# Attention by pairs of heads, transposes by a scaled identity, and rotation, convolution and Fourier mixing in one stage

**Profiler page.** The page is one execution under the profiler, slowest core; times in us unless marked ns, Lnnn a source line. Parts: engine busy times, 40 slices in busy tenths (PEclk is TensorE's granted clock), DMA queues, the critical chain, the costliest instruction groups (busy, mean ns, idle before and its releaser), DMA issues. The chain is left out here.

```text
span 3158.6 us, 45217 instructions
## 1 busy us (share of the span) xinstructions
PE 2706.6 (86%) x19702; PEld 1655.9 (52%) x19702; DVE 1372.4 (43%) x2586; ACT 483.9 (15%) x1170; POOL 43.0 (1%) x67
## 2 busy tenths in 40 slices
PE   6988999999987999987979889879978787756665
PEld 3456844446756888735543333245448686423322
DVE  1764488542473776686431111131476763100001
ACT  1013200000212000233221011020051301100000
POOL 0000000000000000001000000000000000000000
PEclk8989999999998999998979999999999899888878
DMA  8430245442241676120219999991110006699998
GB/s 341 186 133 1 76 191 198 175 160 107 107 187 67 240 273 248 71 88 3 81 38 428 428 428 428 428 367 37 42 35 28 2 33 264 282 428 427 427 427 341
DMA packets 66356, 651.32 MB, mean 206 GB/s; under 512 B 14704, under 2 KB 25584, under 8 KB 26480
## 3 DMA queue, kind: packets, MB, share of 16 engines
q1 hardware_dynamic: 66160, 648.43, 50.8%
HBM read 644.08 MB, written 4.33 MB: 205 GB/s over the span
## 5 line engine op out<-in xcount | busy, mean ns | idle before, releaser
L369 PE MATMUL ps<-HT,ring 128*128 128x256 f32 (+1 forms) x3024 | 902.8, 459 | 27.6 <-DMA ring<-in_w_in 9.8
L369 PEld LDWEIGHTS ps<-HT,ring 128*128 128x128 f32 x3024 | 573.2, 192 | 332.0 <-issue 270.1
L1879 PE MATMUL ps<-ring,arena 128*32 128x256 f32 (+1 forms) x2976 | 371.4, 502 | 108.9 <-DMA ring<-in_moe_w 106.2
L442 DVE SCALAR_TENSOR_TENSOR acc<-ring,sil,acc 128x512 f32<-128x512 f32 x616 | 411.7, 744 | 0.0
L369 PE MATMUL ps<-arena,ring 128*128 128x256 f32 (+3 forms) x1232 | 373.7, 464 | 3.2 <-PEq L644 2.0
L1879 PEld LDWEIGHTS ps<-ring,arena 128*32 128x32 f32 (+1 forms) x2976 | 140.8, 130 | 317.0 <-issue 197.5
L369 PEld LDWEIGHTS ps<-arena,ring 128*128 128x128 f32 (+2 forms) x1232 | 230.1, 188 | 139.3 <-issue 119.2
L890 DVE SCALAR_TENSOR_TENSOR XT<-ps,modcols,XT 128x256 f32<-128x256 f32 x148 | 66.6, 481 | 365.1 <-PE ps L369 229.0
L1900 PE MATMUL ps<-ring,arena 128*32 128x256 f32 x960 | 84.7, 513 | 65.1 <-DMA ring<-in_moe_w 65.1
L1900 PE MATMUL ps<-ring,conv 128*64 128x512 f32 x512 | 116.0, 596 | 26.5 <-DMA ring<-in_moe_w 25.9
L369 PE MATMUL ps<-ring,HT 128*128 128x512 f32 (+1 forms) x288 | 105.1, 523 | 0.0
(11 more groups left out here) (355 smaller groups left out, 2620.0 us busy)
## 6 DMA issues: line engine op xcount, KB each, us to landing
ring<-in_moe_w SPq DMA_DIRECT2D x186, 2048.0 KB, 25.6
ring<-in_w_mod SPq DMA_DIRECT2D x24, 2048.0 KB, 8.0
ring<-in_ada_w SPq DMA_DIRECT2D x24, 2048.0 KB, 7.9
ring<-in_w_up SPq DMA_DIRECT2D x16, 2048.0 KB, 12.3
ring<-in_w_down SPq DMA_DIRECT2D x16, 2048.0 KB, 12.3
ring<-in_w_in SPq DMA_DIRECT2D x10, 2048.0 KB, 10.2
ring<-in_od_w_in SPq DMA_DIRECT2D x6, 2048.0 KB, 25.6
arena<-in_moe_w SPq DMA_DIRECT2D x10, 1024.0 KB, 8.1
```

What stands on the lines that cost most here:

```text
L369: last = nc.tensor.matmul(bank_of(job, j), lhsT, rhs, start=n == 0, stop=n == len(terms) - 1)
L442: ins = nc.vector.scalar_tensor_tensor(out=acc, in0=weights[:, k, :], scalar=s, in1=acc, op0=ALU.mult, op1=ALU.add)
L1879: last = nc.tensor.matmul(K.ps[M * j:M * j + M, 2 * (e % 2) + i, 0:FW], xs[:, e // 4 % 2, e % 4, 4 * h + k, :], weights((m, e, h), k, slic ...
```

**Old kernel.**

| what | value |
|---|---|
| median of three runs | 3164.6 us (3155.89 to 3168.26) |
| profiled execution, its span | 3160.49 us, 3158.6 us |
| busy over the span: TensorE, VectorE, ScalarE, GpSimd | 2706.6, 1372.4, 483.9, 43.0 us |
| rotation, convolution and Fourier mixing, layer 0 and layer 1 | 188.7 to 212.0 us and 913.9 to 930.7 us |
| differential attention, layer 0: window 212 to 272 us | TensorE busy 44.7 us, VectorE 39.8, clock 0.80, DMA 1 GB/s |
| differential attention, layer 1: window 930 to 966 us | TensorE 24.3 us, VectorE 23.8, clock 0.91, DMA 1 GB/s |
| MLA attention | from 1472.8 to 1543.8 us |
| neighbourhood attention: window 2303 to 2352 us | TensorE 45.0 us, VectorE 37.4, clock 0.97, DMA 55 GB/s |
| VectorE in differential attention, 512 keys, mean of one | maximum 0.685 us, scaling pass 0.486, weighted sum 0.751; the copy of the output 0.283, reciprocal 0.156, weight 0.159 |
| VectorE in neighbourhood attention, mean of one | copy of half the scores 0.424 us, bias 0.414, maximum 0.686, scaling pass 0.486, copy of the output 0.285 |

**Computes.**

```python
def diff_attention(q, k, v, lam):            # first block, both layers, 4 heads of two 64-wide halves
    s = jnp.einsum('bqhpd,bkhpd->bhpqk', q, k).astype(jnp.float32) * (ATT_HEAD_DIM ** -0.5)
    p = jax.nn.softmax(s, axis=-1)
    a = p[:, :, 0] - lam * p[:, :, 1]
    return jnp.einsum('bhqk,bkhe->bqhe', a.astype(v.dtype), v)
# beside it: q, k = axial_rope(...); short_conv(u, gb, gc, w, b); fourier_mix(f) = real(fftn(f, axes=(1, 3)))

def dense_attention(q, k, v):                # second block, layer 0 ("MLA"), 8 heads: q, k 96 wide, v 64 wide
    s = jnp.einsum('bqhd,bkhd->bhqk', q, k).astype(jnp.float32) * q.shape[-1] ** -0.5
    return jnp.einsum('bhqk,bkhd->bqhd', jax.nn.softmax(s, -1), v)

# neighbourhood_attention (second block, layer 1), 8 heads, 64 wide:
    s_loc = einsum(q_row, k_win) * scale + bias      # 64 of the latent keys, here as a masked bias over all 256
    s_ctx = einsum(q_row, k_ctx) * scale             # 256 context keys
    p = softmax(concatenate([s_loc, s_ctx]))
    o = p_loc @ v_win + p_ctx @ v_ctx
```

**Change tried.**

`attention_stage` is replaced by two functions. In both, VectorE no longer scales the probabilities: it scales the identity by the reciprocal sums (128 by 128), and TensorE multiplies the unscaled exponentials by it in place of the transpose. In the differential one the weight of the second pass is multiplied by the first pass's sum, the value product of a turn comes ahead of the transposes, and VectorE copies the output ahead of the maxima. In the paired one, for MLA and neighbourhood attention, a turn is two heads: each has two banks of scores and one of transposes, the two heads' value products go to the two halves of the partitions of one bank, and one copy of 128 partitions takes both out. The position bias is added in PSUM, and the zero-padded copy q2 of the queries is gone. `rope_conv_fourier_stage` takes the place of two stages: it rotates through four banks, makes the Fourier products in the other four, and keeps the rotated terms and the transforms in separate buffers.

```diff
-def attention_stage(K, units, work, passes, name="attention", also=()):
...
+def differential_attention_stage(K, units, work, name):
+    nc, U = K.nc, len(units)
+    nb = 3
+    E = work[:, 0:3072].rearrange("p (u s n) -> p u s n", u=nb, s=2)
+    AT = work[:, 3072:4096].rearrange("p (u k q) -> p u k q", u=2, k=4)
+    scaled_ident = K.acc.rearrange("p v (d q) -> p (v d) q", q=P)
+    stat = K.small[:, 0:24].rearrange("p (u s c) -> p u s c", u=4, s=2)
+    def scores(i, s):
+        return 2 * (i % nb) + s
+    with K.block(name) as block:
+        @block.tensor
+        def _(pe):
+            for i in range(U + 3):
+                if i < U:
+                    u = units[i]
+                    if i >= nb:
+                        pe.wait_ge(*K.at("exps_done", 2 * (i - nb + 1)))
+                    for s in range(2):
+                        last = nc.tensor.matmul(K.ps[:, scores(i, s), 0:u["k"].shape[-1]], u["q"][s], u["k"][64 * s:64 * s + 64], start=True, stop=True)
+                    last.then_inc(*K.inc("scores_done"))
+                if i >= 3:
+                    j = i - 3
+                    u = units[j]
+                    pe.wait_ge(*K.at("probsT_done", j + 1))
+                    if j:
+                        pe.wait_ge(*K.at("out_kept", j))
+                    for c, v in enumerate(u["v"]):
+                        last = nc.tensor.matmul(K.ps[:, 7, 0:P], v, AT[:, j % 2, c, :], start=c == 0, stop=c == len(u["v"]) - 1)
+                    last.then_inc(*K.inc("values_done"))
+                if 2 <= i <= U + 1:
+                    j = i - 2
+                    pe.wait_ge(*K.at("probs_done", 2 * (j + 1)))
+                    if j:
+                        pe.wait_ge(*K.at("probsT_done", j))
+                    for c in range(len(units[j]["v"])):
+                        last = nc.tensor.matmul(K.ps[:, 6, c * P:(c + 1) * P], E[:, j % nb, 0, c * P:(c + 1) * P], scaled_ident[:, j % 4],
+                                                start=True, stop=True)
+                    last.then_inc(*K.inc("transposed"))
+        @block.scalar
+        def _(act):
+            for i in range(U + 2):
+                if i < U:
+                    u, b = units[i], i % nb
+                    n = u["k"].shape[-1]
+                    act.wait_ge(*K.at("max_done", i + 1))
+                    if i >= nb:
+                        act.wait_ge(*K.at("transposed", i - nb + 1))
+                    for s in range(2):
+                        nc.scalar.activation(E[:, b, s, 0:n], K.ps[:, scores(i, s), 0:n], ACT.Exp, bias=stat[:, i % 4, s, 0:1],
+                                             accum_out=stat[:, i % 4, s, 1:2]).then_inc(*K.inc("exps_done"))
+                if i >= 2:
+                    j = i - 2
+                    act.wait_ge(*K.at("transposed", j + 1))
+                    if j >= 2:
+                        act.wait_ge(*K.at("values_done", j - 1))
+                    n = P * len(units[j]["v"])
+                    nc.scalar.activation(AT[:, j % 2].rearrange("p k q -> p (k q)")[:, 0:n], K.ps[:, 6, 0:n], ACT.Copy).then_inc(*K.inc("probsT_done"))
+        @block.vector
+        def _(dve):
+            for i in range(U + 4):
+                if i >= 4:
+                    j = i - 4
+                    dve.wait_ge(*K.at("values_done", j + 1))
+                    nc.vector.tensor_copy(units[j]["out"], K.ps[:, 7, 0:P]).then_inc(*K.inc("out_kept"))
+                if i < U:
+                    n = units[i]["k"].shape[-1]
+                    dve.wait_ge(*K.at("scores_done", i + 1))
+                    if i >= 4:
+                        dve.wait_ge(*K.at("exps_done", 2 * (i - 3)))
+                    for s in range(2):
+                        last = nc.vector.tensor_reduce(stat[:, i % 4, s, 0:1], K.ps[:, scores(i, s), 0:n], AX, ALU.max, negate=True)
+                    last.then_inc(*K.inc("max_done"))
+                if 1 <= i <= U:
+                    j = i - 1
+                    u, b, st = units[j], j % nb, stat[:, j % 4]
+                    n = u["k"].shape[-1]
+                    dve.wait_ge(*K.at("exps_done", 2 * i))
+                    if j >= 4:
+                        dve.wait_ge(*K.at("transposed", j - 3))
+                    K.step(dve, nc.vector.reciprocal(st[:, :, 2:3], st[:, :, 1:2]), "dve_step")
+                    nc.vector.tensor_scalar(scaled_ident[:, j % 4], K.ident, st[:, 0, 2:3], None, ALU.mult).then_inc(*K.inc("probs_done"))
+                    K.step(dve, nc.vector.scalar_tensor_tensor(out=st[:, 1, 2:3], in0=st[:, 1, 2:3], scalar=u["weight"], in1=st[:, 0, 1:2],
+                                                               op0=ALU.mult, op1=ALU.mult), "dve_step")
+                    nc.vector.scalar_tensor_tensor(out=E[:, b, 0, 0:n], in0=E[:, b, 1, 0:n], scalar=st[:, 1, 2:3], in1=E[:, b, 0, 0:n],
+                                                   op0=ALU.mult, op1=ALU.add).then_inc(*K.inc("probs_done"))
+    K.end_stage()
+def paired_attention_stage(K, pairs, work, name, also=()):
+    nc, N = K.nc, len(pairs)
+    E = work[:, 0:2048].rearrange("p (u n) -> p u n", u=4)
+    AT = work[:, 2048:4096].rearrange("p (u k q) -> p u k q", u=4, k=4)
+    scaled_ident = K.acc.rearrange("p v (d q) -> p (v d) q", q=P)
+    stat = K.small[:, 0:24].rearrange("p (u c) -> p u c", u=8)
+    def width(j):
+        return P * len(pairs[j]["v"])
+    with K.block(name) as block:
...
+        @block.tensor
+        def _(pe):
+            for j in range(N + 2):
+                if j < N:
+                    if j >= 2:
+                        pe.wait_ge(*K.at("exps_done", 2 * j - 2))
+                    for s in range(2):
+                        nc.tensor.matmul(K.ps[:, 2 * (j % 2) + s, 0:width(j)], pairs[j]["q"][s], pairs[j]["k"][s], start=True, stop=True)\
+                            .then_inc(*K.inc("scores_done"))
+                if 1 <= j <= N:
+                    for s in range(2):
+                        u = 2 * (j - 1) + s
+                        pe.wait_ge(*K.at("probs_done", u + 1))
+                        if u >= 2:
+                            pe.wait_ge(*K.at("probsT_done", u - 1))
+                        for c in range(len(pairs[j - 1]["v"])):
+                            last = nc.tensor.matmul(K.ps[:, 4 + s, c * P:(c + 1) * P], E[:, u % 4, c * P:(c + 1) * P], scaled_ident[:, u % 8],
+                                                    start=True, stop=True)
+                        last.then_inc(*K.inc("transposed"))
+                if j >= 2:
+                    i = j - 2
+                    v = pairs[i]["v"]
+                    pe.wait_ge(*K.at("probsT_done", 2 * i + 2))
+                    if i >= 2:
+                        pe.wait_ge(*K.at("out_kept", i - 1))
+                    for c in range(len(v)):
+                        for s in range(2):
+                            last = nc.tensor.matmul(K.ps[64 * s:64 * s + 64, 6 + i % 2, 0:P], v[c][:, 64 * s:64 * s + 64], AT[:, (2 * i + s) % 4, c, :],
+                                                    start=c == 0, stop=c == len(v) - 1)
+                    last.then_inc(*K.inc("values_done"))
+        @block.scalar
+        def _(act):
+            for j in range(N + 1):
+                if j < N:
+                    n = width(j)
+                    for s in range(2):
+                        u = 2 * j + s
+                        act.wait_ge(*K.at("max_done", u + 1))
+                        if u >= 4:
+                            act.wait_ge(*K.at("transposed", u - 3))
+                        nc.scalar.activation(E[:, u % 4, 0:n], K.ps[:, u % 4, 0:n], ACT.Exp, bias=stat[:, u % 8, 0:1],
+                                             accum_out=stat[:, u % 8, 1:2]).then_inc(*K.inc("exps_done"))
+                if j:
+                    n = width(j - 1)
+                    for s in range(2):
+                        u = 2 * (j - 1) + s
+                        act.wait_ge(*K.at("transposed", u + 1))
+                        if j >= 3:
+                            act.wait_ge(*K.at("values_done", j - 2))
+                        nc.scalar.activation(AT[:, u % 4].rearrange("p k q -> p (k q)")[:, 0:n], K.ps[:, 4 + s, 0:n], ACT.Copy)\
+                            .then_inc(*K.inc("probsT_done"))
+        @block.vector
+        def _(dve):
+            for j in range(N + 3):
+                if j < N:
+                    pair, n = pairs[j], width(j)
+                    for s in range(2):
+                        u = 2 * j + s
+                        dve.wait_ge(*K.at("scores_done", u + 1))
+                        if u >= 8:
+                            dve.wait_ge(*K.at("exps_done", u - 7))
+                        if pair["bias"] is not None:
+                            K.step(dve, nc.vector.tensor_tensor(K.ps[:, u % 4, 0:T], K.ps[:, u % 4, 0:T], pair["bias"][s], ALU.add), "dve_step")
```

(115 more changed lines are left out.)

18 lines of the change are left out of this document (removed).

**Predicted.** Expert weights from DMA set the end and start after the changed stages, where TensorE and VectorE work set the time. Savings 9+7+0+4 = 20 us, of which 18 taken, gave 3146 us, range 3130 to 3161.

**Effect.** New time over old: 0.9879, so faster.

With the change the kernel took 3123.6 us (median of four, 3122.18 to 3125.2), before it 3164.25 us in the runs beside it: a ratio of 0.9879, 95% interval 0.9864 to 0.9894. It is about 40 us faster, 1.2%.

What follows compares the result with a forecast made beforehand.

Steps and rivals of the forecast that it cites:

- Where the saving arrives: Claim that a microsecond saved in the four changed stretches reaches the kernel's end nearly whole.
- the ring: Full in the four changed stretches; the expert weights (DMA) that set the end start after them.
- the step that failed: MLA attention: TensorE nearly saturated, 8.24 us for four units; gain counted as 0.
- dearer transposes: MLA attention: transposes as full matmuls add about 1.4 us to the 8.24 us TensorE takes for four units.
- side-by-side values: MLA attention: pairing 64-column value products gives back 1.5 us if the two halves run side by side.
- taken off the sum: Whole kernel: stage savings 9+7+0+4 = 20 us, of which the prediction took 18.
- 4 us were forecast: Neighbourhood attention: 64-row scores side by side, no score copy or scaling pass; a pair falls from 5.2 us.
- The low end of the span: Neighbourhood attention: 4.2 us a pair, of 4.2 to 5.1 depending on whether the halves run side by side.
- 7 us were forecast: Merged rotation, convolution and Fourier, two layers: the 4.60 us TensorE wait goes, but work is added behind VectorE.
- 9 us forecast: Differential attention: 0.6 us less for each of 16 wide units, about 0.25 for eight narrow ones.
- little in its first 25 us: Differential attention, layer 0: little saved early, as the clock is at its low level and TensorE is the limit.
- its share of 0.6 us a unit: Differential attention: a wide unit, 3.87 us before, falls 0.6 us, TensorE and VectorE each needing about 3.2.

**Why the prediction was right in direction and too small.**

**The main cause.** The change made the kernel 40 us faster (3164.25 to 3123.6 us), and almost half of it lies in the stages that now take heads in pairs: MLA attention fell from 71.6 to 61.4 us, neighbourhood attention from 46.3 to 37.8, 18.6 us of the 39.6 that all changed stages saved. In MLA the reason is that the 64-column value products of two heads run side by side in TensorE: the same 192 records kept it busy for 28.4 us before and 13.9 after. In neighbourhood attention the 64-row score products of the two heads do so as well: 1.06 us a pair, where two heads with zero-padded queries took 1.94, beside 1.02 for 2.04 in the values. That the order of issue carries the gain in the values is shown by a run that issued them head by head instead of alternating: a wide pair's (512 keys) took 1.58 us in place of 1.09, MLA 65.9 and neighbourhood attention 40.8 us. No run takes the pairing of the scores away, so its share is read from the timelines alone. The Trainium skill, page "TensorEngine Tiling (Array Packing)", section "Tiling Modes", says that different tiles can load weights and multiply in parallel; the halved busy time agrees. The other half is 10.2 us from the merged rotation, convolution and Fourier stage and 10.8 us from differential attention.

**Where the saving arrives: right.** The forecast held that the ring is full in these stages and that what they save reaches the end nearly whole. They saved 39.6 us and the profiled span fell by 37.6; 2.5 us were lost where the first experts stream at 427 GB/s. That no weights stream in the changed stages was not so everywhere: in the rotation of layer 0 DMA moved 299 to 446 GB/s from 188 to 200 us. The merge was worth 11 us all the same.

**MLA: the step that failed.** It was forecast at no gain: dearer transposes 1.4 us for four units (a unit is one head and 128 queries), side-by-side values 1.5 us back. Four units (half of eight) now take 7.27 us. Before, they took 8.24 us, the figure that the forecast used, and 8.50 in every other group. By the timelines, start to start, the values gave back 1.6 and the transposes cost 1.1 (0.94 us for 512 keys and 0.49 for 256, in place of 0.53 to 0.59 and 0.32); the scores took 0.2 less, and a wait for VectorE's scaling, 0.3 and 0.6 us by turns, which the sum left out, is gone. That is 1.0 to 1.2 us in each of eight groups of four units, some 9 us; the rest of the 10.2 lies at the stage's two ends. So the sum had the large terms nearly right, and a net of nothing came from a transpose term that was too large and a wait that was put at nothing. Of the some 22 us by which the forecast fell short, MLA is 10.2, neighbourhood attention 4.5, rotation with Fourier 3.2 and differential attention 1.8; 2 more had been taken off the sum.

**The scaled identity: the cost was seen, its weight was not.** That a product by the scaled identity is dearer for TensorE than a transpose was in the forecast. With VectorE's scaling and true transposes put back in the paired stages alone, MLA took 51.3 us, neighbourhood attention 36.0 and the kernel 3108.6: pairing alone is worth 20.3 us in MLA and 10.2 in neighbourhood attention, and the identity gives 10.1 and 1.8 of them back. The Trainium skill, page "TensorE: Matmul & The Clock Gate", section "Terms", calls transpose mode four times faster for FP32. Here the eight transposes of a wide MLA pair take 0.97 us and the eight products by the scaled identity 1.88, a factor under 2, and the measurement decides.

**Neighbourhood attention: direction right, too cautious.** 4 us were forecast, from 4.2 to 5.1 us a pair according to whether the halves overlap. They do, and a pair takes 4.07 us in place of 5.18, so the eight pairs and the ends gave 8.5 us. The low end of the span was the answer.

**Rotation, convolution, Fourier: mechanism right, term too small.** 7 us were forecast. The stages fell by 6.6 and 3.6 us. The merge alone, in the kernel before, gave the same 10 us and the kernel took 3151.9 us, beside 3163.3 for the kernel before; with it taken back alone from the changed kernel it took 3136.3. In layer 0 the wait of 4.60 us had also lowered the clock: it was 0.50 from 196 to 200 us and 0.74 from 200 to 204, and the Fourier products that followed took 9.63 us for 32 records, now 7.4 us for 32 at the higher level.

**Differential attention: 9 us forecast, 10.8 measured, for other reasons; that the sum fits is luck.** The forecast gave layer 0 little in its first 25 us, since the clock would be at its low level, and layer 1 its share of 0.6 us a unit. Layer 0 saved 11.2 us: the 0.50 of 219 to 242 us is not there after. With only the waits at the start of the old loop filled with products, layer 0 took 54.5 us in place of 59.4, so at least 4.9 us are the clock; some 10 us at the low level were left in that run. The shorter loop, 11.14 us for four units in place of 12.65 at the higher level, comes to 6 us for the sixteen. Layer 1 saved nothing. Its loop is shorter too, 6.5 us for two units in place of 7.7, as forecast, but in the new order the last three turns take 8.9 us in place of 5.4, and its start ran about 7 us at the lower level. With TensorE's wait of 3.62 us ahead of this attention filled with products the clock stayed at 1.00 and 33.2 us became 31.2. The wait is not the only thing that lowers the clock: with the stages apart it is 0.71 us, and the clock fell just as long behind the attention's own start.

**What stays open.** Why the new loop keeps or regains the higher clock sooner in layer 0 was not isolated: its transposes are full products and its waits are shorter, and no run here changes only one of these in the differential loop. In MLA with true transposes the mean clock was 0.96, the same as with the change. Nor was it measured how much of the shorter differential loop comes from the order of its turns and how much from the dropped scaling pass.

**What to carry to other kernels.**

Put products that fill only half of the array's columns, or of its rows, next to their partner of the other half, alternating, before counting anything else: it halved their time here. Move a scaling pass from VectorE into TensorE only where TensorE waits for VectorE; where TensorE is busy 60.5 of 61 us, as in MLA, it is a loss of 10 us. Judge a new loop order also by its last turns, and look at the clock behind every thin start.

**What the runs showed of the hardware.**

The 64-column value products of a pair of heads were issued in two orders. Head by head, four products and then four took 1.51 us to the start of what came next, alternating 1.02 us, while two and then two took 0.59 us either way. Four such products of one head took 1.02 us before, 0.255 each: six such steps fit the 1.51, four fit the 1.02, as if a product of the other half could start beside one two places ahead. That is read from two forms only.

The clock can fall behind a thin start and stay at 0.50 for some 23 us with TensorE busy for 2.9 to 4.0 of each 4 us, as in the old attention of layer 0. In the new one a start with TensorE busy for 1.14 of 4 us left it at 1.00, and with the rotation and Fourier stages apart it fell for about 4 us. Stretches with the change (busy time and instructions of TensorE, weight load, VectorE, ScalarE, GpSimd, then the clock):

```profile
208.00:212.00 4.00, 1.14 (x8) 0.45 (x4) 3.61 (x8) 2.78 (x8) 0.00 (x0) 1.00 0.00 0
212.00:216.00 4.00, 3.44 (x26) 2.92 (x27) 3.85 (x14) 2.53 (x9) 0.00 (x0) 1.00 0.01 2
```
